# A transformer layer on eight cores: at most three weight chunks and three expert gathers in flight

**Profiler page.** How to read it: one execution, slowest core, us unless ns; L and a number is a source line. 1 busy time by engine, 2 the same in 40 slices (tenths; PEclk the granted TensorE clock), 3 DMA queues, 4 the chain that set the end, 5 groups by cost and what they waited for, 6 DMA issues and landing times.

```text
span 781.8 us, 6265 instructions; the slowest of 8 cores (778.6 to 781.8 us)
## 1 busy us (share of the span) xinstructions
PE 523.2 (67%) x2737; PEld 181.9 (23%) x2737; DVE 146.5 (19%) x279; ACT 57.9 (7%) x121; POOL 99.7 (13%) x72
## 2 busy tenths in 40 slices
PE   0589899989997989978898678566531000256565
PEld 0134333323333523324344021002210000000000
DVE  0000001000101061102020000000407999700001
ACT  0001201001020020012013000001001000000000
POOL 0000000000000000000000000000232888732100
PEclk9999999999999999989899565556655555565555
DMA  8999999999999999999999999999999999999993
GB/s 261 343 337 337 338 345 340 358 334 342 338 342 333 340 342 341 333 334 332 342 344 342 324 341 343 341 342 334 334 340 345 336 342 334 338 342 341 333 331 133
DMA packets 36809, 259.35 MB, mean 332 GB/s; under 512 B 4356, under 2 KB 5162, under 8 KB 5546
## 3 DMA queue, kind: packets, MB, share of 16 engines
q1 hardware_dynamic: 25920, 187.44, 70.5%
q0 software_dynamic: 9216, 67.11, 25.2%
q10 hardware_dynamic: 1646, 4.40, 1.7%
HBM read 257.89 MB, written 0.26 MB: 330 GB/s over the span
## 4 chain that ended last, share of the span: by engine, by line
DMA 69%; PE 20%; POOL 6%; DVE 2%; issue 2%; ACT 1%; SPq 0%; POOLq 0%
DMA raw_ring<-in_stream 55%; DMA raw_ring<-in_v_tab,work 15%; PE ps L588 12%; POOL raw_ring L365 4%; PE ps L566 3%; POOL main L365 2%; PE ps L724 1%; PE ps L937 1%; PE ps L760 1%; PE ps L672 1%; ACT main L379 1%; PE ps L877 0%; PE ps L575 0%; PE ps L925 0%; PE ps L618 0%
## 5 line engine op out<-in xcount | busy, mean ns | idle before, releaser
L588 PE MATMUL ps<-raw_ring,work 128*128 128x512 f32 x448 | 213.6, 633 | 22.6 <-DMA raw_ring<-in_stream 22.4
L566 PE MATMUL ps<-raw_ring,main 128*32 128x512 f32 x832 | 131.7, 733 | 42.1 <-DMA raw_ring<-in_stream 40.8
L937 PE MATMUL ps<-raw_ring,main 128*32 128x512 f32 x208 | 47.8, 1016 | 118.9 <-DVE main L1204 89.9
L588 PEld LDWEIGHTS ps<-raw_ring,work 128*128 128x128 f32 x448 | 88.2, 202 | 145.7 <-issue 117.4
L365 POOL DMA_INDIRECT main<-in_u_tab,work x9 | 16.6, 1849 | 575.5 <-DVE work L1162 559.3
L379 ACT ACTIVATE main<-ps 128x512 f32<-128x512 f32 (+7 forms) x61 | 28.7, 500 | 395.3 <-PE ps L588 117.9
L1200 DVE CUSTOM_DVE_ANT_0 main<-raw_ring,main 128x2048 f32<-128x2048 f32 x23 | 52.7, 2293 | 3.3
L566 PEld LDWEIGHTS ps<-raw_ring,main 128*32 128x32 f32 x832 | 21.1, 118 | 127.6 <-DMA raw_ring<-in_stream 86.9
L937 PEld LDWEIGHTS ps<-raw_ring,main 128*32 128x32 f32 x208 | 5.3, 138 | 160.2 <-DVE main L1204 90.3
L925 PE MATMUL ps<-raw_ring,main 128*32 128x256 f32 x256 | 25.8, 553 | 24.8 <-DMA raw_ring<-in_stream 19.5
L365 POOL DMA_INDIRECT raw_ring<-in_v_tab,work x26 | 36.9, 1421 | 32.9 <-PE ps L937 29.5
(11 more groups left out here) (171 smaller groups left out, 237.9 us busy)
## 6 DMA issues: line engine op xcount, KB each, us to landing
raw_ring<-in_stream SPq DMA_DIRECT2D x176, 1024.0 KB, 30.4
work<-in_x_t SPq DMA_DIRECT2D x2, 1024.0 KB, 9.7
main<-in_mem_t ACTq DMA_DIRECT2D x1, 2048.0 KB, 20.2
main<-in_keys_t ACTq DMA_DIRECT2D x1, 1024.0 KB
main<-main ACTq DMA_DIRECT2D x24, 32.0 KB, 8.7
main<-in_packed SPq DMA_DIRECT2D x1, 503.0 KB, 19.6
raw_ring<-in_v_tab,work POOLq DMA_INDIRECT x26, 40.3
main<-in_gates ACTq DMA_DIRECT2D x1, 384.0 KB, 11.9
```

The lines of the kernel that those rows point to most:

```text
L566: last = pe.matmul(ps[ROWS * j:ROWS * (j + 1), bank, :], rows_t, w[:, BAND * j:BAND * (j + 1)], start=first, stop=final)
L588: last = pe.matmul(ps[:, 2 + t, :], x_of[:, 4 * (i % 4) + c, t * P:(t + 1) * P], w[:, c, :], start=i % 4 + c == 0, stop=i % 4 == 3 and c == 3)
L937: last = pe.matmul(ps[ROWS * j:ROWS * (j + 1), 0, :], spread[:, m, :], nest[g % NEST][:, BAND * j:BAND * (j + 1)], start=m == 0, stop=m == ...
```

**Starting point.**

| what | value |
|---|---|
| time, median of 3 runs | 783.37 us (782.09 to 785.05) |
| the profiled execution's own time | 783.62 us |
| span of its slowest core | 781.8 us (all cores 778.6 to 781.8) |
| TensorE busy | 523.2 us, 67% |
| VectorE busy | 146.5 us, 19% |
| GpSimd busy | 99.7 us, 13% |
| moved by DMA | 259.35 MB, mean 332 GB/s |
| chain that ended last | DMA 69%, TensorE 20%, GpSimd 6% |

**Reference program.**

```python
h = x @ w_in[l]
a_q, a_k, a_v, b_q, b_kv, b_g, m_q, merge = jnp.split(h, split_at, axis=-1)
o_a = diff_attention(...)
o_b = nsa_attention(...)
o_m = memory_attention(...)
branches = jnp.stack([o_a, o_b, o_m], axis=2)
up = jnp.einsum('btnc,ncd->btnd', branches, w_branch[l])
gates = jax.nn.sigmoid(merge...).reshape(B, T, N_BRANCH, D_MODEL)
y = jnp.sum(gates * up, axis=2) @ w_out[l]
x = layer_norm(ALPHA * x + y, ln1_g[l], ln1_b[l])
x = layer_norm(ALPHA * x + peer_ffn(x, peer_wq[l], peer_keys[l], u_tab, v_tab), ln2_g[l], ln2_b[l])

def peer_ffn(...):
    q = (xf @ w_q).reshape(n_tok, PEER_HEADS, 2, PEER_DKEY // 2)
    s = jnp.einsum('nhcd,hckd->nhck', q, sub_keys)
    s_top, i_top = lax.top_k(s, PEER_TOPK)
    ...
    s_fin, pos = lax.top_k(comb, PEER_TOPK)
    experts = jnp.take_along_axis(cand, pos, axis=-1)
    gate = jax.nn.softmax(s_fin, axis=-1)
    hid = gelu(jnp.einsum('cd,chkd->chk', xc, u_tab[ec]))
    out = jnp.einsum('chk,chkd->cd', gc * hid, v_tab[ec])
```

**Patch.** Each chunk of the stream, from the fourth on, is issued only once the chunk three places back has landed in the ring; each gather, from the fourth on, only once the gather three back has landed in the nest. The waits for a free place stay as they are, and so do the sizes of ring and nest, the order and the bytes.

```diff
 RING = 11
 SCRATCH = 4096
 HW = 2048
+ROWS_FLYING = 3
+CHUNKS_FLYING = 3
 PITCH = HW + 256
...
                 if n >= RING:
 
                     sp.wait_ge(s_used, n - RING + 1)
+                if n >= CHUNKS_FLYING:
+                    back = n - CHUNKS_FLYING
+                    sp.wait_ge(s_ring[back % RING], 16 * (back // RING + 1))
                 sp.dma_start(ring[n % RING], stream[n, :, 0:HW]).then_inc(s_ring[n % RING], 16)
             sp.wait_ge(s_norm, 2)
             sp.dma_start(out, final).then_inc(s_out, 16)
...
                     pool.wait_ge(s_dot, m - NEST + 1)
                 elif m >= PICKS + NEST:
                     pool.wait_ge(s_mixed, m - NEST - PICKS + 1)
+                if m >= ROWS_FLYING:
+                    back = m - ROWS_FLYING
+                    pool.wait_ge(s_gath[back % NEST], 16 * (back // NEST + 1))
                 table = u_tab if m < PICKS else v_tab
                 pool.indirect_dma_start(nest[m % NEST], None, table, bass.IndirectOffsetOnAxis(
                     ap=pick_u[:, m % PICKS:m % PICKS + 1], axis=0)).then_inc(s_gath[m % NEST], 16)
```

**Estimate beforehand.** The prediction took transfers, at about 340 GB/s, to bound the kernel nearly everywhere. From 783.4 us it took 1 us for the uneven finish and added about 2 us for drained moments: 784 us, range 775 to 802 us.

**Outcome.** The kernel now needs 0.71% more time.

| kernel | median | ratio to the kernel before | 95% interval |
|---|---|---|---|
| before | 783.61 us (6 runs) | 1 | |
| with both waits | 789.33 us (6 runs) | 1.0071 | 1.0057 to 1.0085 |

The change makes the kernel 5.7 us slower. Its profiled execution has a span of 788.2 us on the slowest core, core 6; the cores before spread from 778.6 to 781.8 us, now from 781.8 to 788.2 us.

A forecast was written before the change was run, and what follows sets the result against it.

The forecast's parts named there:

- Transfers bound the kernel, and a landing time of 30 us is queue: Nearly everywhere: DMA at about 340 GB/s; chunks land after 30.4 us, gathers after 33.4 us, mostly queue, not work.
- Two queued chunks, 6.2 us of work: In the stream: 2 x 3.1 = 6.2 us of queued work covers 2.3 us for issue, wake-up and first bytes.
- Two queued gathers, 6.2 us of work: In the gathers while VectorE works: 6.2 us of queued work covers 4.1 us for issue, wake-up and first bytes.
- the 2 us beside it: At each gather's re-issue: estimated time for wake-up and first bytes, 2 us, beside 2.14 us of issue.
- Moments in which DMA engines run dry: Drained moments where DMA engines get out of step: added time of about 2 us.
- An even finish: Last 9 us of the run: at most part of the uneven finish's 4.4 us is removed, credited as 1 us.
- The sum of 784 us: Whole kernel: 783.4 - 1 + 2 = 784 us, no change; chance of the same time 0.43.
- The strongest way to a slower end: Gathers: engines out of step by over 2.1 us, 64 gathers lose 0.4 us each, 26 us: 809 us; slower 0.35.

**Why the prediction missed the loss, and where the time went.**

**Main cause.** The kernel got 5.7 us slower (789.33 against 783.61 us, ratio 1.0071) because, with three gathers in flight, GpSimd can't issue the next gather in time while VectorE's dot products run: its issue then takes 2.0 us in the mean in place of 0.94 us, and the DMA falls from 339 to 317.5 GB/s (medians of the cores) between 600 and 680 us, 1.7 MB or about 5.1 us behind. Four runs, each against the kernel before on its chip, show it. With the gathers' wait alone the kernel took 1.0069 times as long; with the stream's wait alone 0.9984. With both waits, but VectorE summing one operand in about the same time instead of multiplying two, the issue was 0.94 us, the rate 339 GB/s and the ratio 0.9989 (0.9974 to 1.0005). With four gathers in flight and the products left in it was 0.9989 (0.9974 to 1.0004).

Point by point:

- *Transfers bound the kernel, and a landing time of 30 us is queue.* Right. With three chunks in flight a chunk landed after 9.3 us, and the stream's stages kept 338 to 342 GB/s.
- *Two queued chunks, 6.2 us of work, cover the stream's re-issue.* Right. SyncE's issue takes 0.33 us, and the stream's wait alone cost nothing.
- *Two queued gathers, 6.2 us of work, cover 2.14 us of issue and 2 us of wake-up and first bytes, so that 2.1 us are left.* This is the step that failed. There was no such reserve. A gather's turn, from its issue to that of the gather three on, was 9.2 to 9.4 us at an issue of 0.94 us, about what three transfers of 3.1 us need. With the issue 1.0 us longer (2.0 us in the mean) it was 10.2 us on the slowest core: of the 1.0 us added at least 0.7 us came through, so that at the short issue at most 0.3 us had been to spare, and beside the dot products less than nothing. The issue of 2.14 us had been read rightly from the rows; the mis-sized term is the 2 us beside it, an estimate that no row showed. Taking from the turn of 10.2 us the issue of 2.0 us and the gather's own transfer of 3.1 us leaves 5.1 us in its place, an estimate from these means. What makes up these 5.1 us, whether landing, wake-up or engines that are out of step, no run took apart.
- *Moments in which DMA engines run dry cost 2 us.* Sized too small: between 600 and 680 us alone the DMA fell 5.1 us behind in the median of the cores and 7.6 us on the slowest.
- *An even finish, at which the DMA engines run out together, gives back 1 us.* The finish did become even: after a share of 0.96 the DMA stops within one window, where it had run out over 9 us. About 2 us came back after 700 us, an estimate from the medians of the cores, which lost 6.2 us of transfers between 585 and 700 us while their spans grew by 4.2 us; no run isolates it. The run meant for it, with the wait at the last 32 gathers alone, made a hole of 4.9 us where the wait began and ended at 1.0027.
- *The sum of 784 us, no change.* Missed: the kernel lost 0.7% (ratio 1.0057 to 1.0085). That 789.3 us still lies in the stated range of 775 to 802 us is owed to its width, as the reserve that the sum rests on wasn't there. The strongest way to a slower end had named the right place, gathers whose reserve is used up, but put it down to engines out of step and priced it at 0.4 us for each of 64; on the slowest core it was 3.39 - 3.1 = 0.3 us each, only for the 25 or so that are issued beside the dot products.

Why the issue is drawn out: in the trace before it was 2.14 us beside the products and 0.94 us without them, and with a one-operand sum in their place it was 0.94 us in both kernels, with and without the waits. So VectorE's being busy isn't enough. The length goes by the moment at which the issue begins. These are a product and an issue of the changed kernel, start and length in us, on the slowest core:

```profile
642.42 2.29 DVE L1208 CUSTOM_DVE_ANT_0 main<-raw_ring,main 128x2048 f32<-128x2048 f32 x1
642.48 3.04 POOL L373 DMA_INDIRECT raw_ring<-in_u_tab,work  x1 [1.85 <-DVE work L1208]
```

The issue begins just after the product and ends 0.8 us after the product's end (645.52 and 644.71 us). The issues at 646.10 and 648.57 us begin in the middle of a product, take 1.87 and 1.84 us, and end 0.8 us after it too; one that falls on the gap between two products, at 634.96 us, takes 0.93 us. In the trace before, the issues follow each other and fall into step with the products, one for each, at a steady 2.14 us; held back until a landing, they come at any moment, and the longest takes 3.04 us.

A sum also writes one column where a product writes 2048. Two issues of the changed kernel, on cores 0 and 2, each with the VectorE instruction beside it, tell this apart from the second operand:

```profile
586.87 0.41 DVE L1152 MATCH_REPLACE8 work<-work 128x256 f32<-128x256 f32 x1
586.83 0.94 POOL L373 DMA_INDIRECT raw_ring<-in_u_tab,work  x1 [2.05 <-DMA raw_ring<-in_u_tab,work]
...
589.27 0.69 DVE L1163 TENSOR_TENSOR work<-work,main 128x512 f32<-128x512 f32 x1
589.50 1.27 POOL L373 DMA_INDIRECT raw_ring<-in_u_tab,work  x1 [1.56 <-DMA raw_ring<-in_u_tab,work]
```

Beside an instruction that reads one array and writes 256 columns the issue stays at 0.94 us. Beside one that reads two arrays it takes 1.27 us and again ends 0.8 us after it. So the second operand in SBUF fits and the output doesn't, though no instruction here reads one array and writes as much as the product. The Trainium skill, page "SBUF — State Buffer", section "Who interferes with whom", says that a VectorE instruction with two SBUF inputs contends with a GpSimd instruction that reads SBUF. The indirect gather reads its row numbers there, and the traces agree, with 2.14 us beside two operands and 0.94 us beside one. In the kernel before this cost nothing, since up to fourteen gathers stood ready: replacing the products by sums there changed the time by a ratio of 1.0003 (0.9990 to 1.0015).

**What to carry to other kernels.**

A depth in flight is enough when the queued places behind the one that landed cover the whole way from a landing to the next first byte, and that way holds the issue at its slowest, as it is beside whatever runs on the other engines. Read it from the turn, the time from one issue to the issue as many places on, against the transfer time of as many: 10.2 us against 9.2 us was one place short, and one place more (3.1 us) restored the rate. And look at GB/s, not only at the DMA's busy share: here the share went only from 0.99 to 0.96 while the rate fell by a tenth, from 338 to 306 GB/s.

**What the hardware showed that was not expected.**

- An indirect gather's issue on GpSimd takes 0.94 us alone or beside a one-operand VectorE sum, and 0.93 to 3.04 us beside a two-operand product of 128x2048 floats (2.29 us each): an issue that meets a product ends 0.8 us after that product.
- Three transfers of 1 MiB in flight were as good as eleven for the stream issued by SyncE: 339 GB/s, with 9.3 us to landing in place of 30.4 us.
- A wait on the landing three back that began only with the `v` gathers first let the queue drain that was deep until then: 171 GB/s for 10 us.
